# Cache copies issued between the splits of a feed-forward turn

**Profile.** How to read it: one execution, slowest core, us unless ns; L and a number is a source line. 1 busy time by engine, 2 the same in 40 slices (tenths; PEclk the granted TensorE clock), 3 DMA queues, 4 the chain that set the end, 5 groups by cost and what they waited for, 6 DMA issues and landing times.

```text
span 3106.3 us, 52475 instructions
## 1 busy us (share of the span) xinstructions
PE 2876.3 (93%) x19546; PEld 2659.6 (86%) x19546; DVE 1196.1 (39%) x2524; ACT 828.0 (27%) x1612; POOL 509.3 (16%) x211
## 2 busy tenths in 40 slices
PE   4999999977899999999969999997869999999998
PEld 4999666567899999999969996665859999999998
DVE  5444555452432222223254445554442222233223
ACT  2111566521221111112031126664122111112110
POOL 1222000022122122112122210001121221112110
PEclk6999999988899999999989999998879999999999
DMA  4121443124444445411021124521244455551111
GB/s 156 43 62 48 140 125 100 51 97 150 138 163 163 150 150 177 150 41 41 14 92 48 55 65 137 146 77 39 97 150 151 150 177 182 187 183 62 41 41 56
DMA packets 182634, 333.36 MB, mean 107 GB/s; under 512 B 30480, under 2 KB 142096, under 8 KB 179664
## 3 DMA queue, kind: packets, MB, share of 16 engines
q1 hardware_dynamic: 171632, 195.20, 20.2%
q0 software_dynamic: 2816, 135.99, 13.0%
q10 hardware_dynamic: 8032, 0.17, 0.2%
HBM read 309.08 MB, written 157.94 MB: 150 GB/s over the span
## 4 chain that ended last, share of the span: by engine, by line
PE 87%; DVE 5%; DMA 3%; issue 3%; ACT 2%; POOL 0%; ACTq 0%; DVEq 0%; SPq 0%; POOLq 0%
PE ps L404 66%; PE ps L1436 3%; PE ps L1450 3%; PE ps L1425 3%; DMA f_raw<-in_w_gate_up_dram 2%; PE ps L1346 2%; DVE g_lo L958 1%; PE ps L1499 1%; DVE hf L943 1%; PE ps L1356 1%; DVE hf L953 1%; PE ps L1487 1%; PE ps L1468 1%; DVE t_buf L943 1%; PE ps L1311 1%
## 5 line engine op out<-in xcount | busy, mean ns | idle before, releaser
L404 PE MATMUL ps<-g_hi,f_hi 128*128 128x352 f32 x2496 | 814.6, 326 | 35.1 <-DVE g_lo L958 35.0
L404 PE MATMUL ps<-g_hi,f_lo 128*128 128x352 f32 x2496 | 810.0, 325 | 0.0
L404 PE MATMUL ps<-g_lo,f_hi 128*128 128x352 f32 x2496 | 808.8, 324 | 0.0
L404 PEld LDWEIGHTS ps<-g_hi,f_hi 128*128 128x128 f32 x2496 | 473.7, 190 | 42.4 <-DVE g_lo L958 42.4
L630 POOL TENSOR_TENSOR f_lo<-f_raw,f_hi 128x2048 fp32r<-128x2048 f32 x66 | 303.6, 4611 | 1229.5 <-ACT f_hi L875 1229.5
L404 PEld LDWEIGHTS ps<-g_hi,f_lo 128*128 128x128 f32 x2496 | 474.7, 190 | 0.0
L404 PEld LDWEIGHTS ps<-g_lo,f_hi 128*128 128x128 f32 x2496 | 474.5, 190 | 0.0
L1269 DVE TENSOR_TENSOR silu<-silu,ps 128x352 f32<-128x352 f32 x132 | 68.8, 521 | 821.4 <-ACT silu L897 821.4
L1279 DVE TENSOR_TENSOR xm<-xm,ps 128x352 f32<-128x352 f32 x528 | 271.1, 520 | 199.4 <-PE ps L404 199.4
L404 PE MATMUL ps<-a_hi,f_hi 128*128 128x352 f32 x1056 | 340.6, 323 | 0.0
L404 PE MATMUL ps<-a_hi,f_lo 128*128 128x352 f32 x1056 | 338.4, 320 | 0.0
(11 more groups left out here) (166 smaller groups left out, 3396.3 us busy)
## 6 DMA issues: line engine op xcount, KB each, us to landing
out_dram<-in_cache_a_dram POOLq DMA_DIRECT2D x16, 8176.0 KB, 27.3
f_raw<-in_w_gate_up_dram SPq DMA_DIRECT2D x44, 1024.0 KB, 31.3
f_raw<-in_w_down_dram SPq DMA_DIRECT2D x22, 1024.0 KB, 4.9
k_near<-in_cache_a_dram SPq DMA_DIRECT2D x16, 1024.0 KB
v_near<-in_cache_a_dram SPq DMA_DIRECT2D x16, 1024.0 KB
w_raw<-in_w_in_dram SPq DMA_DIRECT2D x28, 512.0 KB, 3.9
k_far<-in_cache_a_dram SPq DMA_DIRECT2D x16, 768.0 KB
v_far<-in_cache_a_dram SPq DMA_DIRECT2D x16, 768.0 KB
```

The source lines that it names most:

```text
L404: mm = pe.matmul(out, left(a, c), right(b, c), start=(start and c == 0 and k == 0), stop=(stop and c == n - 1 and k == 2))
```

**Timings so far.**

| what | value |
|---|---|
| device time, median of 3 | 3116.52 us (3111.5 to 3117.1) |
| profiled execution: own time, span | 3107.87 us, 3106.3 us |
| busy: TensorE matmul, VectorE, ScalarE, GpSimd | 2876.3, 1196.1, 828.0, 509.3 us |
| chain that ended last, by engine | PE 87%, DVE 5%, DMA 3%, issue 3%, ACT 2% |
| TensorE busy, 740 to 780 us (end of projection, norm; layer 1) | 19.46 of 40.00 us, granted clock 0.76 |
| TensorE busy, 780 to 820 us (norm, first turn begins) | 29.21 of 40.00 us, granted clock 0.73 |
| TensorE busy in each stretch from 820 to 1540 us (turns of layer 1) | all of it, granted clock 1.00 |
| wait of ScalarE for the first gate block, layer 1 | 21.6 us |

**Computes.**

```python
D_MODEL, DEPTH, DEC_BATCH, DEC_SEQ, D_FF = 1024, 2, 8, 4, 2816   # LA = 2048, LB = 128
cache_a: (DEPTH, DEC_BATCH, LA, 2, 8, 64)    cache_b: (DEPTH, DEC_BATCH, LB, 2, 2, 64)

def rms_norm(x, g):
    xf = x.astype(jnp.float32)
    y = xf * lax.rsqrt(jnp.mean(xf * xf, axis=-1, keepdims=True) + EPS)
    return (y * g.astype(jnp.float32)).astype(x.dtype)

def mix_output_and_ffn(x, oa, ob, on_a, on_b, w_out, g_ffn, w_gate_up, w_down):
    n, l, _ = x.shape
    oa = rms_norm(oa.reshape(n, l, W_A), on_a)
    ob = rms_norm(ob.reshape(n, l, W_B), on_b)
    mix = jnp.concatenate([oa, ob], axis=-1).astype(x.dtype)
    x = x + jnp.einsum('nle,ed->nld', mix, w_out)
    h = rms_norm(x, g_ffn)
    gate, up = jnp.split(jnp.einsum('nld,df->nlf', h, w_gate_up), 2, axis=-1)
    return x + jnp.einsum('nlf,fd->nld', jax.nn.silu(gate) * up, w_down)

# per layer: mix_inputs -> dilated attention and window attention -> mix_output_and_ffn
# for the sample group:
        full_a = jnp.concatenate([cache_a[layer], jnp.stack([ka, va], axis=2)], axis=1)
        full_b = jnp.concatenate([cache_b[layer], jnp.stack([kb, vb], axis=2)], axis=1)
        new_a_s.append(full_a[:, t_len:])
        new_b_s.append(full_b[:, t_len:])
```

**Change tried.** In turns 0 to 7 the two cache copies are issued after the splits of the gate and the up block and ahead of that of the down block; before, they were issued ahead of all three. The instructions and the bytes are the same. `split_f` now takes the block's number.

```diff
--- before.py
+++ after.py
@@ -623,23 +623,25 @@
                         pool.wait_ge(o_done[i].sem, o_done[i].at(l, dd))
                         pool.sem_inc(waits_alone, 1)
                         split_o(i, dd)
-                def split_f(f):
-                    for j in range(3):
-                        pool.wait_ge(f_hi_ready.sem, f_hi_ready.at(l, 3 * f + j + 1))
-                        pool.sem_inc(waits_alone, 1)
-                        nc.gpsimd.tensor_tensor(f_lo[j][:], f_raw[j % 2][:], f_hi[j][:].bitcast(F32), ALU.subtract
-                                                ).then_inc(f_split.sem, 1)
+                def split_f(f, j):
+                    pool.wait_ge(f_hi_ready.sem, f_hi_ready.at(l, 3 * f + j + 1))
+                    pool.sem_inc(waits_alone, 1)
+                    nc.gpsimd.tensor_tensor(f_lo[j][:], f_raw[j % 2][:], f_hi[j][:].bitcast(F32), ALU.subtract
+                                            ).then_inc(f_split.sem, 1)
 
                 with pool.Fori(0, NB) as b:
+                    split_f(b, 0)
+                    split_f(b, 1)
                     pool.dma_start(new_a_s[ds(l, 1), ds(b, 1), 0:LA - TS].rearrange("l b t z h d -> (l b) (t z h d)"),
                                    cache_a[ds(l, 1), ds(b, 1), TS:LA].rearrange("l b t z h d -> (l b) (t z h d)")
                                    ).then_inc(cache_out.sem, 16)
                     pool.dma_start(new_b_s[ds(l, 1), ds(b, 1), 0:LB - TS].rearrange("l b t z h d -> (l b) (t z h d)"),
                                    cache_b[ds(l, 1), ds(b, 1), TS:LB].rearrange("l b t z h d -> (l b) (t z h d)")
                                    ).then_inc(cache_out.sem, 16)
-                    split_f(b)
+                    split_f(b, 2)
                 with pool.Fori(NB, FI) as f:
-                    split_f(f)
+                    for j in range(3):
+                        split_f(f, j)
                 pool.wait_ge(cache_out.sem, cache_out.at(l, 16 * 2 * NB))
                 pool.sem_inc(waits_alone, 1)
                 meet(pool, l, 1)
```

**Predicted.** The prediction took TensorE, busy without a gap, to bound the turns, so only the way into them could gain. Its terms, 13.2 and 12.5 us, sum to 25.7 us less, giving 3091 us, range 3085 to 3099.

**Effect.** New time over old: 0.9894, so faster.

The changed kernel takes 3081.40 us (median of 4, 3078.22 to 3085.08) against 3115.06 us (median of 4). The ratio is 0.9894, 95% interval 0.9876 to 0.9911: about 33 us less.

What follows compares the result with a forecast made beforehand.

Steps and rivals of the forecast that it cites:

- which wait goes: Way into the turns: without a copy beside it the gate block lands in 5 to 10 us; then the projection decides.
- that term: Last square of ScalarE comes 13.2 us earlier in layer 1 and 12.5 us in layer 2, 25.7 us in sum.
- it is ScalarE's order that passes the delay on: Way into the turns: in-order ScalarE stands at the gate block's rounding from 747.2 to 768.76 us; square, roots, norm wait.
- nothing in the turns: Inside the turns: TensorE is busy without a gap, so no gain and no loss is expected there.
- The way to a slower kernel: In the turns: down load crowded, down split held, TensorE waits 3 us in 16 turns; 3139 us, slower chance 0.03.
- Everything behind it (roots, norm, first matmuls) moves with it.: Behind the last square: roots, norm and first matmuls come earlier by the square's 13.2 us and 12.5 us.

**Why the prediction was right and where it was wrong.**

**The main cause.** The kernel is faster because the first 8 MB cache copy of each layer no longer runs beside the first gate and up loads of the turns. ScalarE rounds the gate block ahead of the square of the last chunk, and the feed-forward norm stands behind that square; so a load of 31 us held the norm back while TensorE had run out of projection work. That is 25.5 of the 32.0 us that the profiles show; the other 6.6 us are a clash between VectorE and GpSimd that ended with it. With only the first copy of each layer moved the kernel took 3080.31 us (ratio 0.9905 to 3112.20 us, interval 0.9888 to 0.9922), as fast as the whole change (3081.40 us; 0.9894 against 3115.06 us); with only the seven later ones moved it took 3112.51 us against 3112.20 us before.

**Right: which wait goes.** The prediction said that the gate block would land in 5 to 10 us without a copy beside it and that the projection would then set the time of the square. The median of the gate and up blocks went from 31.3 to 6.3 us (32.1 to 5.9 us for the first two of layer 1), and ScalarE's wait of 21.6 us is gone.

**Right: the size of that term.** The forecast had the last square 13.2 and 12.5 us earlier. Counted from the issue of the loads, it begins at 19.91 instead of 32.97 us and at 19.90 instead of 32.33 us: 13.06 and 12.43 us, 25.5 us together.

**Right: it is ScalarE's order that passes the delay on.** With the copies left where they were and the square put ahead of the rounding, the kernel took 3096.98 us (ratio 0.9955, interval 0.9941 to 0.9969), and the square began 19.90 us after the loads though the block still landed after 31 us. PSUM — Partial Sum Buffer, in the Trainium skill, section Engine vs sequencer instructions, says that the queue of ScalarE is strictly first in, first out; the trace agrees: with only the later copies moved, VectorE had added the last unit at 761.33 us, and ScalarE, idle for 21.32 us until the load came, squared it at 774.21 us.

**Right: nothing in the turns.** In two stretches of 60 us in layer 1, TensorE is busy for all 60.00 us at clock 1.00 before and after, a turn is 68.88 us in both, and the down block still lands in 4.9 us. Only at the start of layer 1's turns was the granted clock low for longer before (0.50 from 804 to 808 us), which cost 1.4 us there and nothing in layer 2. The way to a slower kernel that the prediction named (a crowded down block, a down split held back by the issue of the copy) did not come about: the copy is issued only when the down block has nearly landed (4.1 us behind it in the later turns), and in the first turn that issue takes GpSimd 0.67 and 0.50 us, and less later.

**Wrong: "Everything behind it (roots, norm, first matmuls) moves with it."** This step took the path behind the square as rigid. It got 3.3 us shorter in each layer, because the path held an add of 4.54 us that normally takes 1.26 us. In the kernel before, the square and GpSimd's split of the gate block both came right behind the same late rounding, so VectorE's add of two SBUF tiles (started 771.93 us) met GpSimd's subtraction (770.86 to 775.35 us) and ended only 1.1 us after it: nearly the whole 1.26 us of its own work came behind the split. With the load early, the split is over 5 us ahead of the add. The missing term is 2 x 3.28 = 6.6 us; 25.5 + 6.6 = 32.1 us, against 32.0 us measured between the issue of the loads and the start of TensorE's unbroken run of matmuls. Holding just that split until the last unit had been added, with the first copy still behind the two splits, brought the add back to 4.49 us and the stretch from 49.57 to 52.80 us, with no DMA at work beside the add; the kernel took 3085.96 us. The add of 4.54 us stood on the chain of before, while the 26 adds of its line have a shortest of 1.26 and a median of 1.96 us. The median is itself the same clash with a shorter split: the add at 713.24 us took 1.96 us and ended 1.1 us behind a projection split (711.68 to 714.08 us), and the one at 747.43 us, with no split beside it, took 1.26 us. These rows would have given the term.

SBUF — State Buffer, in the Trainium skill, section Who interferes with whom, states this rule: a VectorE instruction with two inputs in SBUF contends with a GpSimd instruction that reads SBUF. The trace agrees, and the one that came second was held until the first was through: the add's end lies 1.1 us behind the split's end in the kernel before and in the one with the split held. The same section says that a VectorE instruction with at most one SBUF input does not contend with GpSimd, outside the modes that use two ports. The trace agrees: VectorE's product of an SBUF chunk and a PSUM row at 783.36 us, beside the second split (782.71 to 787.23 us), is one of two that take 2.54 us together, 1.3 us each as elsewhere, and the subtraction of two SBUF tiles behind them takes 2.52 instead of 1.25 us. That last clash is in the changed kernel as well.

**Wrong: the range.** It left 6 us to the fast side of 3091 us. The missing 6.6 us alone use these up: 3116.52 - 32.1 = 3084.4 us. The other 3.0 us down to 3081.40 us are of the size by which the level itself moves: the forecast started from 3116.52 us, the median of three runs, and fourteen later runs of the kernel before have a median of 3112.20 us. The measured ratio by itself allows 28 to 39 us.

**What to carry to other kernels.**

- Where a large background transfer may be issued freely, look for the one load that an in-order engine waits for on the critical path, and keep the transfer away from that one; here 2 of 16 placements were worth 32 us and the other 14 nothing that could be measured.
- When an event on the path moves, go through every instruction behind it and compare its duration with that of its siblings in the trace: one that is much longer may be waiting for a neighbour engine, as the add of 4.54 us was here, and the move may end or begin that clash.

**What was not expected.**

The copy and the loads do not share evenly. The first copy of layer 1 takes 27.4 us with the two 1 MB loads beside it (before) and 27.5 us without them (after), while the loads take 32.1 us beside it and 5.9 us alone (medians of that stretch). Before, the gate block landed about 4 us behind the copy, as if almost nothing of them moved while it ran. In the page of before, the copies' queue moved 135.99 MB in 2816 packets (48 KB each on average) and the queue of all loads 195.20 MB in 171632 packets (1.1 KB each). DMA: Bandwidth & Descriptors, in the Trainium skill, section Queues, rings and completion order, says that an engine takes turns between its queues by packets, not by bytes; with packets so unequal that would starve the loads as seen. No run here varied the packet size, so this is argued, not shown.
